# The distance in SBUF between what TensorE loads and what it moves, set to 64 bytes in a stream of split fp32 weights

### Which function is being tuned?

```python
y  = norm(x) @ w_in                      # 2048 -> the mixer's columns
h  = x + mix(y) @ w_out                  # 2048 -> 2048
k, v = norm(mem) @ wk, norm(mem) @ wv    # 2048 -> 2048 each
h  = h + attend(norm(h) @ wq, k, v) @ wo
h  = h + relu(norm(h) @ w_up) ** 2 @ w_down      # 2048 -> 8192 -> 2048
x2 = norm(h)
z  = x2 @ w_in_2                         # 2048 -> 8192
out = layer_norm(x2 * ALPHA + attend_2(z) @ w_out_2)
```

### What was edited?

The tiles that TensorE reads are made 16 elements (64 bytes) longer, start at a multiple of 256 bytes, and are seen through two views, one that begins at the start and one that begins 64 bytes behind it. Which view a block's weights use follows from weights_on, and which view its activations use from operand_of. The second operand starts at 64 modulo 256 and the hidden activations at 0. No instruction is added or taken away. The diff:

```diff
--- before.py
+++ after.py
@@ -332,7 +332,10 @@
     def __init__(self, nc):
         self.nc, self.at, self.top = nc, (nc.sbuf_base + 31) // 32 * 32, 0
 
-    def take(self, name, *shape, dt=F32):
+    def take(self, name, *shape, dt=F32, past=None):
+
+        if past is not None:
+            self.at += (past - self.at) % 256
         size = math.prod(shape[1:]) * (2 if dt == BF16 else 4)
         tile = self.nc.alloc_sbuf_tensor_at(name, list(shape), dt, offset=self.at)
         self.at = (self.at + size + 31) // 32 * 32
@@ -389,12 +392,17 @@
     def tiles(self, room):
         take = room.take
 
+
         at = room.at
-        self.raw = [take(f"weights_raw{j}", P, SLOT_K, COLS) for j in range(SLOTS)]
+        raw = [take(f"weights_raw{j}", P, SLOT_K * COLS + 16, past=0) for j in range(SLOTS)]
         room.at = at
-        self.rest = [take(f"weights_rest{j}", P, SLOT_K, COLS, dt=F32R) for j in range(SLOTS)]
-        self.head = [take(f"weights_head{k}", P, HALF_K, COLS, dt=F32R) for k in range(RING)]
-        self.operand = take("operand_head", P, KT, T, dt=F32R), take("operand_rest", P, KT, T, dt=F32R)
+        rest = [take(f"weights_rest{j}", P, SLOT_K * COLS + 16, dt=F32R, past=0) for j in range(SLOTS)]
+        head = [take(f"weights_head{k}", P, HALF_K * COLS + 16, dt=F32R, past=0) for k in range(RING)]
+        both = [take("operand_" + x, P, KT * T + 16, dt=F32R, past=0) for x in ("head", "rest")]
+        place = lambda x, on, n: x[:, on:on + x.shape[1] - 16].rearrange("p (k n) -> p k n", n=n)
+        self.raw, self.rest, self.head = ({on: [place(x, on, COLS) for x in tiles] for on in (0, 16)}
+                                          for tiles in (raw, rest, head))
+        self.operand, self.moved = ([place(x, on, T) for x in both] for on in (0, 16))
         self.cst = take("constants", P, N_CONST)
         self.par = take("parameters", P, 2 * P)
         self.junk = take("junk", P, D, dt=BF16)
@@ -435,7 +443,8 @@
         self.h = take("h", P, NT, D)
         later = room.at
 
-        self.second = take("second_operand_head", P, KT, T, dt=F32R), take("second_operand_rest", P, KT, T, dt=F32R)
+        self.second = (take("second_operand_head", P, KT, T, dt=F32R, past=64),
+                       take("second_operand_rest", P, KT, T, dt=F32R, past=64))
         behind = room.at
         self.xk, self.xv, self.qh = take("xa_k_T", P, KT, T), take("xa_v", P, NT, D), take("xa_head_q_T", P, XD // P, T)
         self.e, self.e_T = take("xa_weights", P, NT, T), take("xa_weights_T", P, NT, T)
@@ -443,7 +452,7 @@
 
         room.at = behind
         self.relu = [take(f"mlp_relu{g}", P, 2, T) for g in range(2)]
-        self.hid = [take("mlp_hidden_" + x, P, KT, T, dt=F32R) for x in ("head", "rest")]
+        self.hid = [take("mlp_hidden_" + x, P, KT, T, dt=F32R, past=0) for x in ("head", "rest")]
 
         self.fin_gain = take("norm_final_rows", P, D)
 
@@ -637,6 +646,7 @@
         for l in range(first, last):
             yield l
             block, slot = BLOCKS[OF_HALF[2 * l]], l % SLOTS
+            raw = self.raw[self.weights_on(OF_HALF[2 * l])][slot]
             part = 2 * l - block.half
             first = block.row + part * HALF_K * P
             rows = slice(first, first + SLOT_K * P)
@@ -646,24 +656,24 @@
             if TABLES_FROM <= l < TABLES_FROM + 2 * AH and l % 2 == 0:
                 self.sync_table((l - TABLES_FROM) // 2)
             if block.cols == COLS:
-                sp.dma_start(self.raw[slot][:, :, :],
+                sp.dma_start(raw[:, :, :],
                              w[rows, block.col:block.col + COLS].rearrange("(k p) n -> p k n", p=P)) \
                     .then_inc(*self.weights_arrived[slot].inc())
                 continue
 
-            sp.dma_start(self.raw[slot][:, :, 0:LORA],
+            sp.dma_start(raw[:, :, 0:LORA],
                          w[rows, LORA_COL:LORA_COL + LORA].rearrange("(k p) n -> p k n", p=P)) \
                 .then_inc(*self.weights_arrived[slot].inc())
-            sp.dma_start(self.raw[slot][:, :, LORA:3 * P],
+            sp.dma_start(raw[:, :, LORA:3 * P],
                          w[rows, 4 * GDN_W:4 * GDN_W + 96].rearrange("(k p) n -> p k n", p=P)) \
                 .then_inc(*self.weights_arrived[slot].inc())
 
     def half_tiles(self, n):
 
-        cols = BLOCKS[OF_HALF[n]].cols
+        cols, on = BLOCKS[OF_HALF[n]].cols, self.weights_on(OF_HALF[n])
         rows = slice(n % 2 * HALF_K, (n % 2 + 1) * HALF_K)
-        return (self.raw[n // 2 % SLOTS][:, rows, 0:cols], self.head[n % RING][:, :, 0:cols],
-                self.rest[n // 2 % SLOTS][:, rows, 0:cols])
+        return (self.raw[on][n // 2 % SLOTS][:, rows, 0:cols], self.head[on][n % RING][:, :, 0:cols],
+                self.rest[on][n // 2 % SLOTS][:, rows, 0:cols])
 
     def scalar_split(self, n):
         if n >= HALVES:
@@ -683,10 +693,16 @@
         self.dve.wait_ge(self.head_made, n + 1)
         self.dve.tensor_tensor(rest, raw, head.bitcast(F32), ALU.subtract).then_inc(self.rest_made, 1)
 
+    def weights_on(self, b):
+
+        return 0 if BLOCKS[b].flip or self.operand_of(b) is self.moved else 16
+
     def operand_of(self, b):
         if BLOCKS[b].hidden:
             return self.hid
-        return self.second if B_Q <= b < B_WO or B_MLP <= b < B_IN2 else self.operand
+        if B_Q <= b < B_WO or B_MLP <= b < B_IN2:
+            return self.second
+        return self.operand if B_OUT <= b < B_MLP or b >= B_OUT2 else self.moved
 
     def tensor_block(self, b, needs=None):
 
@@ -825,7 +841,7 @@
             self.act.wait_ge(*self.n_pe.at(f"t{pair}", u))
             for c in range(2):
                 ct = 2 * pair + c
-                i = self.act.activation(self.operand[0][:, ct, :], self.ps[2 + pair % 6][:, c * T:(c + 1) * T], ACT.Copy,
+                i = self.act.activation(self.moved[0][:, ct, :], self.ps[2 + pair % 6][:, c * T:(c + 1) * T], ACT.Copy,
                                         scale=self.pcol(gain, ct))
             i.then_inc(*self.n_act.inc(f"h{pair}", u))
 
@@ -835,7 +851,7 @@
             for c in range(2):
                 ct = 2 * pair + c
                 src = self.ps[2 + pair % 6][:, c * T:(c + 1) * T]
-                out, h = self.operand[1][:, ct, :], self.operand[0][:, ct, :].bitcast(F32)
+                out, h = self.moved[1][:, ct, :], self.moved[0][:, ct, :].bitcast(F32)
                 i = self.dve.scalar_tensor_tensor(out=out, in0=src, scalar=self.pcol(gain, ct), in1=h, op0=ALU.mult,
                                                   op1=ALU.subtract)
             i.then_inc(*self.n_dve.inc(f"r{pair}", u))
@@ -983,7 +999,7 @@
                 self.act.wait_ge(*self.block_used(B_K))
             for k in range(2):
                 ct = 2 * pair + k
-                i = self.act.activation(self.operand[0][:, ct, :], self.ps[pair % 2][:, k * T:(k + 1) * T], ACT.Copy,
+                i = self.act.activation(self.moved[0][:, ct, :], self.ps[pair % 2][:, k * T:(k + 1) * T], ACT.Copy,
                                         scale=self.pcol("norm_mem", ct))
             i.then_inc(*self.n_act.inc(f"h{pair}", 1))
 
@@ -993,8 +1009,8 @@
             self.dve.wait_ge(*self.n_act.at(f"h{pair}", 1))
             for k in range(2):
                 ct = 2 * pair + k
-                i = self.dve.scalar_tensor_tensor(out=self.operand[1][:, ct, :], in0=self.ps[pair % 2][:, k * T:(k + 1) * T],
-                                                  scalar=self.pcol("norm_mem", ct), in1=self.operand[0][:, ct, :].bitcast(F32),
+                i = self.dve.scalar_tensor_tensor(out=self.moved[1][:, ct, :], in0=self.ps[pair % 2][:, k * T:(k + 1) * T],
+                                                  scalar=self.pcol("norm_mem", ct), in1=self.moved[0][:, ct, :].bitcast(F32),
                                                   op0=ALU.mult, op1=ALU.subtract)
             i.then_inc(*self.n_dve.inc(f"r{pair}", 1))
```

### Where does the old version spend its time?

How to read it: one execution, slowest core, us unless ns; L and a number is a source line. 1 busy time by engine, 2 the same in 40 slices (tenths; PEclk the granted TensorE clock), 3 DMA queues, 4 the chain that set the end, 5 groups by cost and what they waited for, 6 DMA issues and landing times.

```text
span 2404.5 us, 42730 instructions
## 1 busy us (share of the span) xinstructions
PE 2360.4 (98%) x18612; PEld 2116.1 (88%) x18612; DVE 1374.0 (57%) x1985; ACT 1067.1 (44%) x1648; POOL 162.3 (7%) x199
## 2 busy tenths in 40 slices
PE   6999999999999999999999999999999999999998
PEld 6999999978887788998998998998997999989886
DVE  4478776665566455445545445454445556657676
ACT  5444444444444345444443443443444444445452
POOL 0010212111211000000010010000000000000000
PEclk9999999999999999999999999999999999999999
DMA  6545445533443476445655665555555555565653
GB/s 227 177 140 176 144 143 161 168 102 105 145 134 129 142 266 225 143 140 179 224 185 186 191 192 183 188 192 188 184 189 175 184 184 184 177 200 170 179 180 122
DMA packets 233208, 414.77 MB, mean 172 GB/s; under 512 B 28402, under 2 KB 49397, under 8 KB 231861
## 3 DMA queue, kind: packets, MB, share of 16 engines
q1 hardware_dynamic: 213708, 385.39, 50.4%
q10 hardware_dynamic: 19312, 26.65, 3.2%
HBM read 401.43 MB, written 18.44 MB: 175 GB/s over the span
## 4 chain that ended last, share of the span: by engine, by line
PE 94%; DVE 3%; ACT 1%; DMA 1%; issue 1%; SPq 0%; POOL 0%; ACTq 0%; DVEq 0%
PE bank L717 47%; PE bank L720 32%; PE bank L1565 1%; PE bank L1575 1%; PE bank L1572 1%; PE bank L2001 1%; PE bank L2017 1%; PE bank L1892 1%; PE bank L2009 1%; PE bank L1276 1%; PE bank L1908 1%; PE bank L1270 1%; ACT weights_head L677 1%; DMA weights_raw<-in_mlp_w_up_dram 1%; PE bank L1548 1%
## 5 line engine op out<-in xcount | busy, mean ns | idle before, releaser
L684 DVE TENSOR_TENSOR weights_rest<-weights_raw,weights_head 128x1024 fp32r<-128x1024 f32 (+1 forms) x696 | 848.3, 1225 | 692.0 <-ACT weights_head L677 690.8
L677 ACT ACTIVATE weights_head<-weights_raw 128x1024 fp32r<-128x1024 f32 (+1 forms) x696 | 735.2, 1057 | 1017.8 <-PE bank L717 556.3
L717 PE MATMUL bank<-operand_head,weights_head 128*128 128x256 f32 x1968 | 585.4, 297 | 4.2 <-DVE weights_rest L684 2.7
L717 PE MATMUL bank<-operand_rest,weights_head 128*128 128x256 f32 x1968 | 556.8, 283 | 0.0
L717 PE MATMUL bank<-operand_head,weights_rest 128*128 128x256 f32 x1968 | 556.7, 283 | 0.0
L717 PEld LDWEIGHTS bank<-operand_head,weights_head 128*128 128x128 f32 x1968 | 376.7, 191 | 25.5 <-issue 9.9
L717 PEld LDWEIGHTS bank<-operand_rest,weights_head 128*128 128x128 f32 x1968 | 377.4, 192 | 0.6
L717 PEld LDWEIGHTS bank<-operand_head,weights_rest 128*128 128x128 f32 x1968 | 376.8, 191 | 0.0
L717 PE MATMUL bank<-second_operand_head,weights_head 128*128 128x256 f32 x1280 | 359.3, 281 | 0.2 <-DVE second_operand_rest L917 0.2
L717 PE MATMUL bank<-second_operand_rest,weights_head 128*128 128x256 f32 x1280 | 357.3, 279 | 0.0
L717 PE MATMUL bank<-second_operand_head,weights_rest 128*128 128x256 f32 x1280 | 357.1, 279 | 0.0
(11 more groups left out here) (390 smaller groups left out, 2359.8 us busy)
## 6 DMA issues: line engine op xcount, KB each, us to landing
weights_raw<-in_w_in_dram SPq DMA_DIRECT2D x120, 1024.0 KB, 5.3
weights_raw<-in_mlp_w_up_dram SPq DMA_DIRECT2D x64, 1024.0 KB, 5.2
weights_raw<-in_mlp_w_down_dram SPq DMA_DIRECT2D x64, 1024.0 KB, 5.1
weights_raw<-in_w_out_dram SPq DMA_DIRECT2D x32, 1024.0 KB, 5.2
weights_raw<-in_xattn_wk_dram SPq DMA_DIRECT2D x16, 1024.0 KB, 6.3
weights_raw<-in_xattn_wv_dram SPq DMA_DIRECT2D x16, 1024.0 KB, 5.3
weights_raw<-in_xattn_wq_dram SPq DMA_DIRECT2D x16, 1024.0 KB, 5.1
weights_raw<-in_xattn_wo_dram SPq DMA_DIRECT2D x16, 1024.0 KB, 5.1
```

What stands on the lines that cost most here:

```text
L677: self.act.activation(head, raw, ACT.Copy).then_inc(self.head_made, 1)
L684: self.dve.tensor_tensor(rest, raw, head.bitcast(F32), ALU.subtract).then_inc(self.rest_made, 1)
L717: m = pe.matmul(bank[:, o:o + T], w[:, k, c * P:(c + 1) * P], x[:, kt, :], **kw)
```

### How fast was the old version?

| | |
|---|---|
| time, median of 3 | 2402.47 us |
| profiled execution | 2405.77 us |
| its span | 2404.5 us |
| granted TensorE clock, mean | 0.996 |
| TensorE matmul busy | 2360.4 us (98%) |
| TensorE weight load busy | 2116.1 us (88%) |
| VectorE busy | 1374.0 us (57%) |
| ScalarE busy | 1067.1 us (44%) |
| GpSimd busy | 162.3 us (7%) |
| moved by DMA | 414.77 MB, 172 GB/s |
| chain that ended last | PE 94%, DVE 3%, ACT 1%, DMA 1% |

### Faster or slower?

About level: a run takes 0.48% less time than it did.

The changed kernel takes 2391.89 us (median of 6 runs, 2385.72 to 2393.42) against 2402.64 us before: ratio 0.9952, 95% interval 0.9939 to 0.9964. It is faster by 10.8 us, where 122 us had been forecast.

The account below looks back on a forecast made before the run. TensorE was taken to bound the kernel. Gains of 174 us (all collisions gone) or about 71 us (extra falling with signed distance) were taken as some 122 us: predicted 2280 us, range 2228 to 2404.

Parts of the forecast that it names:

- TensorE bounds the stream: Stream of split weights: TensorE busy 98% of the span, 94% of the chain; steady time is matmul count times spacing.
- the distance has a part in the spacing: Blocks differing in operand offset modulo 256 had different spacings: 120.1 against 116.7 ns, weights loaded; 227.0 against 233.3, weights moving.
- the reads of the two operands collide: Reason given for 10.0 to 20.0 ns per matmul beyond its columns; all collisions gone would gain 174 us.
- the extrapolation from four points: From spacings at distances 0, +32, 0 and -32, guessed the extra at +64 (gone or about 6.7 ns) and -64.
- the two sums: Gain over all five groups: 174 us if all collisions go, about 71 us if the extra falls with signed distance.
- The 5904 matmuls that load weights and move operand: Blocks on operand, distance 0 to +64: gain of 13.4 ns each (79 us), or 6.7 ns each.
- The 3840 on the second operand: Weights loaded, second_operand moving, +32 to +64: gain of 10.0 ns each (38 us), or 3.3 ns each.
- The 1536 on the hidden activations: Weights moving, mlp_hidden loaded, -32 to +64: gain of 20.0 ns each (31 us), or 13.3 ns each.
- The 1152 with weights moving and operand loaded at +64: Blocks on operand moved from distance 0: gain of 13.7 ns each, or 7 ns each.
- The 768 at -64: Value blocks and four of the second input projection, from 0: gain of 13.7 ns each, or loss of 12 each.
- the smaller of the forecast's sums: About 71 us gain, with the extra falling to about 6.7 ns at +64 and some 26 ns at -64.
- waits at the ends of blocks: Nearly all the gain lies on the path, but some of it would return as waits at block ends; no size given.

### Why was the prediction wrong?

The direction was right; the size was off by a factor of eleven (122 us forecast, 10.8 us measured). A distance here is the start of what moves minus the start of what is loaded, modulo 256 bytes; a spacing is the time from the start of one matmul to the next. Point by point:

- That TensorE bounds the stream, and that the time is count times spacing, was right. Summed over the five groups of matmuls, the change of spacing gives 9.0 us (11.5 us with means over the whole traces) against 10.8 us measured.
- That the distance has a part in the spacing was right. With the activations of the MLP at 0 and then at 160, the curve over 16 distances moved along with them in 24 of 32 places, to within 0.3 ns; the other 8 differ by 0.7 to 3.5 ns, so the distance is not all of it. The reason that the forecast gave, that the reads of the two operands collide, is not shown by any run.
- The step that failed is the extrapolation from four points. The forecast took what a matmul costs beyond its columns (10 to 20 ns) to go away at 64 bytes, or to fall steadily with the signed distance, and took about the mean of the two sums (174 and 71 us). Measured, the curve is not monotonic: blocks with weights loaded have 119.9 ns at 0, 116.7 at 32, 117.8 at 64 and 120.0 at 96; those with weights moving 227.2, 233.4, 229.0 and 233.5. With weights moving the best place is 0, where the blocks on operand stood before the change. And no distance brought either kind to the 106.7 or 213.3 ns that the forecast had counted for the columns alone: the lowest are 113.3 and 226.9.
- So the terms came out as follows. The 5904 matmuls that load weights and move operand gained 13.6 us and not 40 to 79. The 3840 on the second operand lost 4.2 us, where 13 to 38 had been put down as gain. The 1536 on the hidden activations gained 6.8 us and not 20 to 31. The 1152 with weights moving and operand loaded at +64 lost 2.2 us, where 8 to 16 had been put down as gain. The 768 at -64 lost 5.0 us; the two sums had a loss of 9 and a gain of 11. With only the 5904 put at +64, and the rest at the distances of before, the kernel was 13.2 us faster than before, with the whole change 10.8: the rest brought no gain.
- What the forecast did not know: at 64 bytes apart the blocks with weights loaded have two steady levels, 113.3 and 117.8 ns a matmul. The fast one is 6.7 ns above the columns' 106.7, which is what the smaller of the forecast's sums had put in at +64. But this is luck, as the curve does not fall with the distance, and some 93 of 100 such matmuls of the changed kernel ran at the slow one. Had all been fast, that would be worth 9744 x 0.93 x 4.4 ns = 40 us more, an estimate. The address, the stage and the data do not fix the level: when small matmuls were added in the second and third quarter of the MLP, the fourth quarter, with nothing changed in it or in its tiles, took 87.04 us for its 768 matmuls with weights loaded, and in the changed kernel it took 90.45. With the sign turned in these blocks (-64 and not +64) 78 of 100 ran at the fast level, and the kernel took 2370.19 us, 33.0 us less than before.
- The forecast had some of the gain coming back as waits at the ends of blocks. None did: TensorE is busy in all of a steady stretch before and after, and the steps of over 150 ns (weights loaded) or 280 ns (weights moving) add up to 509.9 us before and 506.0 us after.

The main cause of the measured 10.8 us, then, is the step of 2.3 ns (120.1 to 117.8) in the 5904 matmuls that load weights and move the operand, 13.6 us; the other four groups together lose 4.6 us of it (+4.2, +2.2 and +5.0 against -6.8 us).

Some things stay open. Why the distance matters: the runs show the spacing at each distance and not what the two operands share. What picks the level: in the traces it changes behind interruptions or hiccups of the stream, and once behind a stretch with weights moving that had no break; small matmuls added at the start of 64 runs of 24 matmuls led to 117.8 ns in all 64; but no rule came out by which it could be foretold. The sign of the distance was turned together with the starts of the tiles, so that the sign is what makes the fast level frequent rests on few cases: the whole kernel, and two blocks of each sign in the two kernels that went through the 16 distances, fast at -64 and slow at +64. Nor is it known what the 6.7 ns are that stay at the fast level: with half of the columns loaded the down blocks went only from 228.9 to 228.5 ns, and with nearly all of VectorE's and ScalarE's splitting and most of the DMA left out they stayed at 228.9. No kernel without weight loads was tried.

### What carries over to other kernels?

Where TensorE streams 4-byte operands without a break, read the spacing from start to start by block and compare blocks that differ only in where their tiles lie: differences of 2 to 6% in the spacing are there to be had by placement (in the time of this kernel 0.4% by the change and 1.4% with the sign turned). Sweep the distance in one kernel, one value per block, before placing anything; four points do not make a curve, and the best distance differs between the forms (of those tried, 0 with 512 columns moving and -64 with 256), so one rule for all blocks gives back in one what it gains in another. When two executions or stretches of the same code differ, look for levels in the steps before giving an average a meaning.

### What did the runs show of the hardware that was not expected?

- The spacing of matmuls at a granted clock of 1.00 depends on the distance between loaded and moving operand modulo 256 bytes: 113.3 to 120.0 ns for 256 columns, 226.9 to 234.6 ns for 512. In 8 of 32 places a second kernel with the same distances had another value, by 0.7 to 3.5 ns. This sits beside the Trainium skill, "TensorE: Matmul & The Clock Gate", section "Step-by-step: what each phase is for", by which TensorE has two independent read ports and loading the next weights takes no read bandwidth from the running matmul. The traces fit badly with two reads that do not touch each other: with 512 columns moving, 16 bytes of distance (0 to 240 modulo 256) changed the spacing from 227.2 to 234.3 ns in one kernel and from 226.9 to 233.3 ns in another. Whether it is read bandwidth that they share, no run shows.
- The same stretch of matmuls with weights loaded, at the same addresses, has two levels, 113.3 and 117.8 ns, each steady for hundreds of matmuls (87.04 and 90.45 us for 768).
- In some blocks with weights moving at -64 of the changed kernel the steps alternate between 231 and 236 ns, in others they are all 233 or 234; the mean of 233.3 is the same and hides it.
